# Order of the first loads in a two-block transformer kernel: identity and parameters ahead of the weights, the rest behind

### What does this kernel compute?

```python
def first_block(x, mem, ...):
    h = x
    for l in range(DEPTH):                                   # DEPTH = 2
        h = h + 0.5 * swiglu_ffn(rms_norm(h, ffn1_norm[l]), ffn1_w_in[l], ffn1_w_out[l])
        h = h + hybrid_mixer(rms_norm(h, mix_norm[l]), ...)   # stick-breaking and gated delta rule
        h = h + memory_cross_attention(rms_norm(h, xattn_norm[l]), rms_norm(mem, mem_norm[l]), ...)
        h = h + 0.5 * swiglu_ffn(rms_norm(h, ffn2_norm[l]), ...)
    return rms_norm(h, final_norm)

def second_block(x, rel_bias, ...):                          # x is first_block's result
    win_bias, win_valid = window_bias_and_mask(rel_bias, s)  # rel_bias is (32 buckets, 12 heads)
    for l in range(DEPTH):
        x = x + 0.5 * swiglu(rmsnorm(x, norm_ffn1[l]), ...)
        ...                                                  # three attention mixers; two add rel_bias
        x = x + 0.5 * swiglu(rmsnorm(x, norm_ffn2[l]), ...)
    return rmsnorm(x, norm_final)
```

### What does the change do?

Only the identity columns of `const` are loaded at first, on ScalarE's queue, followed by `param`. SyncE issues `h`, the first 20 weight units, then the other columns of `const` and `mem`, then the further weights; `final` follows after the bias rows have been stored. The bias matmul comes after the first feed-forward, and ScalarE copies and stores the bias rows behind the first mixer's projection, from `final` in place of `bias_mem`. All four first units are split ahead of the square sums of h, and ScalarE loads the activation table with the square root at the start.

```diff
+FIRST_UNITS = 20
...
             pe.wait_ge(sems["mem_sq"], 15)
+            pe.wait_ge(sems["bias_row_sb"], 1)
...
-                if n == 0:
-                    act.wait_ge(sems["bias_stored"], 16)
                 if n < 3:
                     act_mem_key(E, n)
...
             sp.dma_start(h[:, :, :], x_t).then_inc(sems["x_loaded"], 16)
+            load_units(sp, 0, FIRST_UNITS)
+            sp.dma_start(const[:, P:N_CONST], consts[:, P:N_CONST]).then_inc(sems["const_loaded"], 16)
+            sp.dma_start(mem[:, :, :], mem_t).then_inc(sems["mem_loaded"], 16)
             early = UNIT_BASE[1] - 56
-            load_units(sp, 0, early)
+            load_units(sp, FIRST_UNITS, early - FIRST_UNITS)
...
             sp.wait_ge(sems["bias_stored"], 16)
+            sp.dma_start(final[:, :], finals[0]).then_inc(sems["final_loaded"], 16)
...
-            pe.wait_ge(sems["const_loaded"], 16)
-            pe.wait_ge(sems["param_loaded"], 16)
+            pe.wait_ge(sems["ident_loaded"], 16)
...
+                    pe_ffn(E, 0, E.normed(0), 0, turn(E.state(0), 1, FFN_TURNS), nothing)
+                    pe_turn_scaled(E, 0, FFN_TURNS)
                     if E.l == 0 and E.block == 0:
+                        pe.wait_ge(sems["const_loaded"], 16)
+                        pe.wait_ge(sems["param_loaded"], 16)
                         nc.tensor.matmul(bank[6][0:N_BIAS, :], lhsT=param[0:32, AT_REL:AT_REL + N_BIAS],
                                          rhs=c("onehot")[0:32, :], start=True, stop=True).then_inc(sems["bias_row_ps"], 1)
-                    pe_ffn(E, 0, E.normed(0), 0, turn(E.state(0), 1, FFN_TURNS), nothing)
-                    pe_turn_scaled(E, 0, FFN_TURNS)
...
-            act.dma_start(const[:, :], consts).then_inc(sems["const_loaded"], 16)
+            act.dma_start(const[:, 0:P], consts[:, 0:P]).then_inc(sems["ident_loaded"], 16)
             act.dma_start(param[:, :], params).then_inc(sems["param_loaded"], 16)
-            act.dma_start(final[:, :], finals[0]).then_inc(sems["final_loaded"], 16)
+            act.preload_act_table_set("sqrt_and_others")
...
                 act_turned(E.normed(0), 1, FFN_TURNS, gain(E, "ffn1", 0, KT))
+                for s in range(2, SLOTS if E.block == 0 else 2):
+                    first_hi(s)
                 for hf in range(2):
                     for t in range(TT):
                         act_square(first, hf, t)
                 for t in range(TT):
                     act_root(first, t)
-                if E.block == 0:
-                    act.wait_ge(sems["bias_row_ps"], 1)
-                    act.dma_start(mem[:, :, :], mem_t).then_inc(sems["mem_loaded"], 16)
-                    nc.scalar.activation(bias_mem[0:N_BIAS, 0:2 * TOK], bank[6][0:N_BIAS, :], ACT.Copy).then_inc(sems["bias_row_sb"], 1)
-                    act.wait_ge(sems["bias_row_sb"], 1)
-                    rows = bias_mem[0:N_BIAS, 0:2 * TOK].unsqueeze(1).broadcast_to([N_BIAS, P, 2 * TOK])
-                    act.dma_start(scratch, rows).then_inc(sems["bias_stored"], 16)
-                    for s in range(2, SLOTS):
-                        first_hi(s)
...
                         act_mix1_project(E)
+                        if E.l == 0:
+                            act.wait_ge(sems["bias_row_ps"], 1)
+                            nc.scalar.activation(final[0:N_BIAS, 0:2 * TOK], bank[6][0:N_BIAS, :],
+                                                 ACT.Copy).then_inc(sems["bias_row_sb"], 1)
+                            act.wait_ge(sems["bias_row_sb"], 1)
+                            rows = final[0:N_BIAS, 0:2 * TOK].unsqueeze(1).broadcast_to([N_BIAS, P, 2 * TOK])
+                            act.dma_start(scratch, rows).then_inc(sems["bias_stored"], 16)
                         act_gdn(E)
...
                 dve_turned(E.normed(0), 1, FFN_TURNS, gain(E, "ffn1", 0, KT))
+                for s in range(2, SLOTS if E.block == 0 else 2):
+                    first_lo(s)
                 dve_mean(E.state(0))
                 for t in range(TT):
                     dve_rstd(E.state(0), t)
-                for s in range(2, SLOTS if E.block == 0 else 2):
-                    first_lo(s)
...
                     dve_ffn(E, 0, 0, 1, nothing)
+                    if E.block == 0 and E.l == 0:
+                        dve.wait_ge(sems["const_loaded"], 16)
...
-                sq = hn_sq[:, b % 2, 0:TOK]
+                sq = bias_mem[:, b % 2 * TOK:(b % 2 + 1) * TOK]
```

More of the change, by code:

```diff
@@ L336, in build @@
         bank_free = [sem(f"bank_free{s}") for s in range(SLOTS)]
-        for name in ("const_loaded", "param_loaded", "x_loaded", "mem_loaded", "bias_row_ps",
+        for name in ("ident_loaded", "const_loaded", "param_loaded", "x_loaded", "mem_loaded", "bias_row_ps",
                      "bias_row_sb", "bias_stored", "bias_loaded", "bias_window", "zeros", "mem_sq",
```

### What did one profiled run look like?

The page is one execution under the profiler, slowest core; times in us unless marked ns, Lnnn a source line. Parts: engine busy times, 40 slices in busy tenths (PEclk is TensorE's granted clock), DMA queues, the critical chain, the costliest instruction groups (busy, mean ns, idle before and its releaser), DMA issues.

```text
span 2844.1 us, 39525 instructions
## 1 busy us (share of the span) xinstructions
PE 2706.2 (95%) x14978; PEld 2314.8 (81%) x14978; DVE 1546.7 (54%) x2107; ACT 1383.9 (49%) x2169; POOL 235.2 (8%) x147
## 2 busy tenths in 40 slices
PE   5999989899999998989999999999999999999998
PEld 3788988778888797877887888888888888878887
DVE  2555654555555567354555555556555555556554
ACT  3445524554454462445444444455544444455543
POOL 1000021000000002100100000243000000244000
PEclk8999999999999999999999999999999999999999
DMA  7654312445555541133654555324555555323554
GB/s 192 199 186 140 119 45 89 134 134 185 185 185 185 163 163 45 61 116 121 218 185 156 186 184 169 116 93 129 190 185 182 187 186 171 120 96 120 195 183 139
DMA packets 118746, 429.23 MB, mean 151 GB/s; under 512 B 12860, under 2 KB 14524, under 8 KB 118204
## 3 DMA queue, kind: packets, MB, share of 16 engines
q1 hardware_dynamic: 116464, 420.27, 45.1%
q10 hardware_dynamic: 2124, 6.71, 1.2%
HBM read 422.74 MB, written 4.19 MB: 150 GB/s over the span
## 4 chain that ended last, share of the span: by engine, by line
PE 87%; DVE 6%; ACT 3%; DMA 2%; issue 2%; ACTq 0%; POOL 0%; SPq 0%; DVEq 0%
PE bank L430 71%; PE bank L450 3%; PE bank L1444 2%; DVE lo_slots L418 2%; DMA raw<-w_full 2%; PE bank L622 1%; PE bank L1491 1%; PE bank L1460 1%; ACT hi_slots L404 1%; PE bank L569 1%; ACT xn L537 0%; PE bank L986 0%; PE bank L768 0%; PE bank L779 0%; PE bank L997 0%
## 5 line engine op out<-in xcount | busy, mean ns | idle before, releaser
L418 DVE TENSOR_TENSOR lo_slots<-raw,hi_slots 128x1024 fp32r<-128x1024 f32 x740 | 914.4, 1240 | 819.8 <-ACT hi_slots L404 819.8
L404 ACT ACTIVATE hi_slots<-raw 128x1024 fp32r<-128x1024 f32 x788 | 830.8, 1057 | 715.8 <-PE bank L430 663.4
L430 PE MATMUL bank<-hi_slots,x_hi 128*128 128x512 f32 x1600 | 636.9, 398 | 19.1 <-DVE lo_slots L395 9.5
L430 PE MATMUL bank<-hi_slots,x_lo 128*128 128x512 f32 x1600 | 626.7, 392 | 0.0
L430 PE MATMUL bank<-lo_slots,x_hi 128*128 128x512 f32 x1600 | 625.8, 391 | 0.0
L430 PE MATMUL bank<-x_hi,hi_slots 128*128 128x256 f32 x1280 | 375.8, 294 | 4.7 <-DVE x_lo L601 3.7
L430 PEld LDWEIGHTS bank<-hi_slots,x_hi 128*128 128x128 f32 x1600 | 302.9, 189 | 83.4 <-issue 12.4
L430 PE MATMUL bank<-x_lo,hi_slots 128*128 128x256 f32 x1280 | 366.7, 287 | 0.0
L430 PE MATMUL bank<-x_hi,lo_slots 128*128 128x256 f32 x1280 | 366.2, 286 | 0.0
L430 PEld LDWEIGHTS bank<-hi_slots,x_lo 128*128 128x128 f32 x1600 | 302.3, 189 | 64.7
L430 PEld LDWEIGHTS bank<-lo_slots,x_hi 128*128 128x128 f32 x1600 | 303.1, 189 | 60.0
(11 more groups left out here) (294 smaller groups left out, 2968.6 us busy)
## 6 DMA issues: line engine op xcount, KB each, us to landing
raw<-w_full SPq DMA_DIRECT2D x792, 512.0 KB, 3.3
bias_rows<-bias_mem ACTq DMA_DIRECT2D x1, 3072.0 KB
bias_mem<-bias_rows SPq DMA_DIRECT2D x1, 2304.0 KB, 11.4
const<-consts ACTq DMA_DIRECT2D x1, 1728.0 KB, 9.8
h<-x_t SPq DMA_DIRECT2D x1, 1024.0 KB, 9.6
mem<-mem_t ACTq DMA_DIRECT2D x1, 1024.0 KB, 4.9
out_t<-h SPq DMA_DIRECT2D x4, 256.0 KB, 2.3
final<-finals ACTq DMA_DIRECT2D x1, 512.0 KB, 13.3
```

The source lines that it names most:

```text
L404: nc.scalar.activation(w_hi[s], raw[s][:, :], ACT.Copy).then_inc(hi_ready[s], 1)
L418: nc.vector.tensor_tensor(w_lo[s], raw[s][:, :], w_hi[s].bitcast(F32), ALU.subtract).then_inc(lo_ready[s], 1)
L430: mm = nc.tensor.matmul(out, lhsT=a, rhs=b, start=start and n == 0, stop=stop and n == len(passes) - 1)
```

### How long did it take before?

| | |
|---|---|
| time, median of three runs | 2845.44 us (2845.43 to 2847.02) |
| the profiled execution's own time | 2846.26 us |
| span of the profiled execution | 2844.1 us |
| TensorE (PE) busy | 2706.2 us, 95% of the span |
| VectorE (DVE) / ScalarE (ACT) busy | 1546.7 us (54%) / 1383.9 us (49%) |
| mean granted TensorE clock | 0.978 of full speed |
| loads and stores, once each | `const` 1728 KB, `h` 1024 KB, `mem` 1024 KB, `final` 512 KB, `param` 220 KB, `bias_rows` 3072 KB |
| weight loads | 792 of 512 KB, median 3.3 us from issue to landing |

### Faster or slower?

About level: a run takes 0.49% less time than it did.

| | before | after |
|---|---|---|
| median | 2845.44 us (5 runs, 2845.13 to 2847.72) | 2832.10 us (5 runs, 2829.66 to 2833.74) |
| ratio after / before | | 0.9951, 95% interval 0.9936 to 0.9965 |
| span of the profiled execution | 2844.1 us | 2831.0 us |
| mean granted TensorE clock | 0.978 | 0.978 |

The account below looks back on a forecast made before the run. The prediction took TensorE to be starved in the first 75 us, where the change acts. It summed 2845.4 - 28 (start) + 3 (store at its new place) = 2820 us, range 2811 to 2833.

Parts of the forecast that it names:

- What bounds the start: First 75 us: TensorE is starved by parameters behind 1.7 MB of constants, late splits, and weight loads during the 3 MB store.
- the third unit's 6.9 us wait: At the start: the third weight unit waits 6.9 us because ScalarE first makes and stores the bias rows.
- The gain at the start: First 75 us: earlier first transposes, shorter split and product waits and warmer matmuls together save about 28 us.
- the wait for the first transpose: At the start: with fewer loads ahead of the weights, first transposes come at about 7.7 us, not 12.6 (-4.9).
- the split waits: At the start: splitting all four first units before the square sums cuts 9.5 us of waits to about 3 (-6.5).
- the product waits: At the start: TensorE's 16.0 us wait for SwiGLU products falls to about 1 us (-15).
- the warmer clock: At the start: warmer matmuls may give 2 us more.
- No stall from the constants and memory tokens behind unit 20: Behind unit 20: 2.5 MB queue while up to eight units, some 22 us of matmul, lie ahead of TensorE; no stall.
- The store at its new place: Start of delta-rule stage: a 19 us load issued near 305 us lands some 6 us late, partly hidden: +3 us.
- The way to the other side: Delta-rule stage: the store holds up weights for the full two loads, 34 us, nothing hidden, about 2851 us; slower 0.03.

### Why the gain was half of what was forecast: the store was moved, and its cost went with it

The main cause of the outcome: the 3 MB store of the bias rows slows the weight loads that are in flight with it. Taking it away from the starved start gave 19 us by the traces and 21 by the times; at its new place, the start of the delta-rule stage, it cost 14 us by the traces and 18 by the times. With only one of the 128 copies of each row stored, the kernel before took 2824.22 us in place of 2845.44, and the changed kernel 2814.13 in place of 2832.10. With the full store issued where ScalarE then splits no weights for over 50 us, the changed kernel took 2814.63 us. So with the store cut in both, the rest of the change is worth 10 us (2824.22 to 2814.13).

- *What bounds the start.* Right: TensorE waited for parameters behind the constants, for late splits and for weight loads slowed by the store. With the store alone cut in the kernel before, the second transpose of hidden products came at 55.2 us and not at 74.3. One reason was too narrow: the forecast put the third unit's 6.9 us wait down to the bias rows, but their copy and issue took 2.0 us of ScalarE's time ahead of that split (29.94 to 31.92), and the squares, a table load and the roots of h 4.3 (25.68 to 29.94).
- *The gain at the start, forecast as 28 us.* Too small by 5: that transpose came 33.2 us sooner, at 41.06. Of the terms, the wait for the first transpose went from 12.6 to 6.2 us (4.9 forecast, 6.4 measured), the split waits from 9.5 to 4.1 (6.5 forecast, 5.4 measured), the product waits from 16.0 to none (15 forecast). The most mis-sized term was the warmer clock: 2 us forecast, 4.6 measured as TensorE's busy time for the same 134 instructions (36.1 to 31.5 us, granted clock 0.85 and 1.00). The bias matmuls, another 1.8 us of TensorE's time, left this stretch too, but they had filled a part of the wait for the first split, so the split waits fell by less.
- *No stall from the constants and memory tokens behind unit 20.* Right: TensorE's chain is unbroken from 21 to 109 us, from 30 us on in sets of 48 matmuls of 10.9 us. The two loads (2688 KB, a little more than the 2.5 MB of the forecast) are issued at 53 us; ScalarE then waited 2.6 us for one weight load, TensorE not at all.
- *The store at its new place, forecast as +3 us.* This step failed. The forecast took one load of 19 us, for a split in the second group of the stage (from 317.67 us before the change), landing 6 us late and partly hidden. The trace shows two, of 16.6 and 20.5 us, one after the other on the chain, and the first was for a split of the first group, ahead of a square root that needs no weight. ScalarE stood 8.2 us in front of that split, and VectorE waited 13.4 us for the root behind it (5.9 with one row stored). Then ScalarE stood 13.1 us in front of one split of the second group and 1.5 us in front of the next, and the gates of the decay came behind these. The first exponential of the decay came at 315.05 us with the store and at 300.85 with one row of it: 14.2 us. The way to the other side that the forecast named (the store holds up both loads in full, 2851 us) had the mechanism right; not all of the two loads' 37 us was lost.
- *No other cost stood in the forecast.* There was one. The load of the final norm's weights, now directly ahead of the 2.3 MB load of the bias window, came with a weight load of 13.0 us in place of 12.0, a wait of TensorE behind it of 3.0 us in place of 1.6, and a lower granted clock after that wait; layer 2's last feed-forward took 189.75 us against 185.65 before, and 184.9 with that load moved 24 weight units later. In four traces with the load in this place the feed-forward took 187.7 to 189.8 us, in four without it 184.9 to 185.65, so it cost 2 to 5 us. A further 5.1 us went in layer 2's mixer, at a lower granted clock (0.94 against 0.96), but the change need not be its cause: two executions of the unchanged kernel took 287.9 and 290.4 us there, and the kernel before with one row stored 293.4, as long as the changed kernel's 293.05.

The sum by the traces: 35.0 us of lead at the end of the first feed-forward and 2.0 more before the delta-rule stage, 12.3 given back there by the first exponential and 2.2 by the end of the layer, 5.1 in layer 2's mixer, 0.8 behind it, 4.1 in its last feed-forward, and 1.0 regained later: 13.5 us. The small terms are no larger than what executions differ by: the 2.0 us ahead of the delta-rule stage belong to a stretch that took 63.1 and 60.6 us in two executions of the unchanged kernel. The forecast range of 2811 to 2833 us held the time only near its upper end, and by luck, since a gain sized too small hid part of a loss sized far too small.

The order of the first loads, which gives the change its name, is the smaller part as far as it was tried: with the constants ahead of the parameters again, the second transpose came 5.3 us later (46.36 against 41.06) and the kernel took 2835.23 us, 3.1 more, with runs that overlap. How the rest of the 10 us divides among the earlier splits, the preloaded table and the later loads of `mem` and `final` is not shown.

The Trainium skill, page "DMA: Bandwidth & Descriptors", section "Issuing engines are not separate DMA queues", says that transfers started from different engines run on the same 16 DMA engines and interleave. The traces agree that the two queues are not independent: a store on ScalarE's queue stretched SyncE's weight loads from a median of 4.1 to 16.6 us.

### What carries over to other kernels?

A transfer that is moved out of a starved stretch is still to be paid where it lands: look there for the next loads that an engine waits for in program order, and for what stands behind that engine's wait. A stage with idle DMA is not enough; the stretch must have no weight awaited for as long as the transfer lasts (here some 45 us). The same store, whole, issued about 50 us later in such a stretch gave 2814.63 us in place of 2832.10. To size such a move, cut the transfer to almost nothing at the old place and at the new one.

### What did the hardware show that was not expected?

- The store's packets are slow for their size. From 262 to 310 us of the changed kernel its queue took 52.1% of 16 engines' time for 1548 packets of 2 KB on average, which is 0.521 x 48 x 16 / 1548 = 0.26 us a packet; the weights' 1211 packets of 3.6 KB on average took 25.6%, 0.16 us a packet. Its 3.15 MB cost as much time as all 16 engines have in 25 us (0.521 x 48).
- The store's packets took about half of the engines' time, but a 512 KB load beside it took four times as long, 16.6 against 4.1 us. It was much the same at the start of the kernel before (a median of 15.2 us from 30 to 76 us; 3.4 with one row stored). Why it is more than twice as long is not shown.
- A wait of 3.0 us in front of a run of matmuls cost 2.3 us more behind it, at a lower granted clock (13.19 us at 0.82 against 10.90 at 1.00 for 48 matmuls); after a wait of 0.9 us there was no such cost. The cost does not simply grow with the wait: at 75.40 us of the kernel before, 3.8 us of wait cost 1.1 (11.97 us).
